# Attention two query tiles at a time: one exp, one mask and one add for a pair of tiles, and a mixer loop of 96 turns in place of 192

## The chip, the cores and the metric

The kernel runs on the 8 cores of one Trainium2 chip, each core with its own prompt of 2048 tokens and its own 4 sample tokens; the cores exchange nothing. The metric is the device time of the slowest core in microseconds (us). Three executions of the kernel before took 1949.96, 1951.91 and 2119.39 us, with a median of 1951.91 us.

## The reference, cut to what matters

One decoder layer: a half-step SwiGLU FFN, a mixer, a second half-step FFN, a final norm. The mixer adds three branches, each gated: dilated sliding-window attention (A), an HGRN2 recurrence (B), and cross attention into 256 memory tokens (C). The change touches A:

```
ATT_GROUPS = ((128, 1), (512, 4), (2048, 16))   # (window, dilation); 3 groups x 4 heads x 128
# query t reads keys t - j*dil, j = 0..window//dil; regrouped by residue mod dil this is a
# causal band over 128-query blocks that see their own block and the previous one
s = einsum(q, k) * Dh**-0.5, masked to the band;  p = exp(s - lse);  o = p @ v
# the groups' outputs are summed per head slot with weights proportional to their softmax denominators
```

The kernel keeps, for a head slot, the unnormalised sum of exp(s) v and the sum of exp(s) over all three groups, and divides at the end.

## The kernel before, in words

All activations are held transposed: features on the 128 partitions, tokens along the free axis. The program is written engine by engine in one order (`P.op`, `P.dma`): each engine runs its instructions in the order in which the program emits them, and an instruction waits on semaphores for the writers and readers of its buffers. So the order of emission is the schedule, and an instruction that waits holds up all that stands behind it on its engine.

Three stages follow each other: FFN 1 (0 to about 540 us), the mixer (540 to 1145 us), merge with the output projection and FFN 2 (to the end).

**The mixer** goes over 12 units (4 head slots s times 3 groups g, g fastest; g = 0, 1, 2 has dilation 1, 4, 16). A unit is 16 query tiles of 128. In a unit, query tile b of a strided subsequence of nb tiles (nb = 16, 4, 1) reads its own key tile and, if b > 0, the one before it. `att_tiles` gives two functions. `scores(tile)` (L623 to L640) takes a PSUM bank, does one or two 128-column matmuls (L631, L634), one exp on ACT (L637) into a buffer of `ptr`, and one multiplication by the mask on DVE (L638). `pv(tile, pt)` (L642 to L662) takes another bank, does two or four 128-column matmuls (values L645, L648; a matrix of ones for the denominators L650, L653), and puts the result into `acc`: for g = 0 a copy on ACT (L660), else an add on DVE (L662), whose place in `acc` has a step of 4 or 16 tokens.

**The loop** in `mixer` has 192 turns, one per tile. Turn gt emits, in this order: `scores(gt + 2)`; one step of `bg`, a chain of generators for the other branches (HGRN2 for the prompt, then for the samples, then the memory attention; in the last unit the samples' attention); steps of `proj`, the next unit's q, k, v projection; one step of `fins`, the division of a finished head slot; and `pv(gt)`. `proj` has 19 steps, 15 projections of 8 matmuls each (L599) and 4 steps that transpose v by four tiles (L609) and copy it out (L614 on ACT, L616 on DVE). They are spread over turns 0 to 13 of a unit: the 15 projections are through by turn 10, turns 11 to 13 have the 4 transposes, and turns 14 and 15 have no `proj` step at all. Turn 14 emits the first `scores` of the next unit.

**Buffers.** `psA` is a ring of 5 PSUM banks, taken in turn by `scores`, `pv`, each projection and each group of transposes; `psB` (2 banks) and one more bank belong to the background branches. `ptr` is a ring of 4 buffers of 256 columns. An HGRN2 pair step (`hg_pair`) goes from PE (L825) to four state updates on DVE (L830) to a copy on ACT (L844) to PE again (L838), over successive background steps.

Weights come over the POOL queue, two units ahead; outputs leave over the SP queue.

Of the kernel before, what the change touches and what calls it, by code (L numbers as in the profile page):

```python
# [194 lines left out]
def build_nc():  # L195
# [65 lines left out]
    cbf = nc.alloc_sbuf_tensor("cbf", [128, 1024], BF16)  # L261
# [10 lines left out]
    mask2 = cbf[:, 256:512]  # L272
    hmask4 = cbf[:, 512:1024]
# [15 lines left out]
    def consts():  # L289
# [18 lines left out]
        P.op(POOL, lambda e: e.tensor_copy(out=mask2, in_=t[:, 0:256]), reads=[dt_], writes=[dc])  # L308
        for j_ in range(4):
            P.op(POOL, lambda e, j_=j_: e.tensor_copy(out=cbf[:, 512 + j_ * 128:640 + j_ * 128], in_=t[:, 256:384]), reads=[dt_], writes=[dc])  # L310
# [238 lines left out]
    ptr = Ring([Buf(r2a(512)) for i in range(4)])  # L549
# [69 lines left out]
    def att_tiles(s, g, si):  # L619
# [6 lines left out]
        def scores(tile):  # L626
            b = tile % nb
            p0 = tile * 128
            w = 128 if b == 0 else 256
            sc = psA.next()  # L630
            P.op(PE, lambda e: e.matmul(sc.t[:, 0:128], lhsT=kT_[:, p0:p0 + 128], rhs=qT_[:, p0:p0 + 128], start=True, stop=True),  # L631
                 reads=[d_q_, d_k_], writes=[sc.d])
            if b > 0:
                P.op(PE, lambda e: e.matmul(sc.t[:, 128:256], lhsT=kT_[:, p0 - 128:p0], rhs=qT_[:, p0:p0 + 128], start=True, stop=True),  # L634
                     reads=[d_q_, d_k_], writes=[sc.d])
            pt = ptr.next()
            P.op(ACT, lambda e: e.activation(out=pt.t[:, 0:w], in_=sc.t[:, 0:w], func=AF.Exp, scale=SCALE), reads=[sc.d], writes=[pt.d])  # L637
            P.op(DVE, lambda e: e.tensor_tensor(out=pt.t[:, 0:w], in0=pt.t[:, 0:w], in1=mask2[:, 0:w], op=ALU.mult),  # L638
                 reads=[pt.d, dc], writes=[pt.d])
            return pt  # L640

        def pv(tile, pt):  # L642
            r, b = tile // nb, tile % nb
            ob = psA.next()
            P.op(PE, lambda e: e.matmul(ob.t[:, 0:128], lhsT=vg_[:, tile, :], rhs=pt.t[:, 0:128], start=True, stop=(b == 0)),  # L645
                 reads=[pt.d, d_v_], writes=[ob.d])
            if b > 0:
                P.op(PE, lambda e: e.matmul(ob.t[:, 0:128], lhsT=vg_[:, tile - 1, :], rhs=pt.t[:, 128:256], start=False, stop=True),  # L648
                     reads=[pt.d, d_v_], writes=[ob.d])
            P.op(PE, lambda e: e.matmul(ob.t[:, 128:256], lhsT=ones_b, rhs=pt.t[:, 0:128], start=True, stop=(b == 0)),  # L650
                 reads=[pt.d, d_one], writes=[ob.d])
            if b > 0:
                P.op(PE, lambda e: e.matmul(ob.t[:, 128:256], lhsT=ones_b, rhs=pt.t[:, 128:256], start=False, stop=True),  # L653
                     reads=[pt.d, d_one], writes=[ob.d])
            start = r + dil * 128 * b
            da = d_acc if g == 2 else [d_acc[start // 512]]
            av = acc[:, :, start:start + dil * 127 + 1:dil]
            iv = ob.t[:, 0:256].rearrange("p (a n) -> p a n", a=2)
# [643 lines left out]
    def mixer():  # L1302
        tiles = [att_tiles(s, g, u % 2) for u, (s, g) in enumerate(order)]
# [9 lines left out]
        proj, nproj, fins, pts = iter(()), 0, iter(()), {}  # L1313
        pts[0] = tiles[0][0](0)
        pts[1] = tiles[0][0](1)
        for gt in range(192):
            u, t = divmod(gt, 16)
            if t == 0:
# [25 lines left out]
            if t == 15 and order[u][1] == 2:  # L1344
# [153 lines left out]
```

How the kernel before makes its waits and increments, by code:

```python
                def body(e):  # L136
                    for rec in self.ops[eng_name]:
                        for s, k in rec["waits"]:
                            e.wait_ge(sems[s], semval[s][k])
                        inst = rec["fn"](e)
                        if rec["sig"]:
                            inst.then_inc(sems[rec["stream"]], 16 if rec["dma"] else 1)
```

## Time and profile before

| | |
|---|---|
| median of 3 executions | 1951.91 us |
| the profiled execution's own time | 1953.68 us |
| its span, slowest core (core 7) | 1952.1 us |
| spans of the 8 cores | 1941.0 to 1952.1 us |
| busy share PE, DVE, ACT, POOL | 93%, 40%, 35%, 5% |
| granted TensorE clock, mean of core 7 | 0.967 |
| PE busy and granted clock, 0 to 540 us | 515.71 us, 0.99 |
| PE busy and granted clock, 1145 to 1952 us | 782.70 us, 0.99 |

The span runs from the first to the last instruction of the slowest core, and 1.6 us of the execution's time lie around it. A clock of 1.00 is 2.4 GHz and 0.50 is 1.2 GHz; a share between them is a mean over both. A busy PE counts the time to the modelled end of its matmuls, so that two matmuls in a row overlap in the rows: what one costs is the distance of two starts.

### The profile page before, as it was taken

To read this page: it belongs to the slowest core of one execution; us is meant where nothing else is said; L and a number is where in the kernel's file an instruction comes from. 1 tells how busy PE (TensorE), PEld (TensorE's weight loads), DVE (VectorE), ACT (ScalarE), POOL (GpSimd) and SP (SyncE) were. 2 spreads that over 40 slices of the span, in tenths; PEclk is the share of its full clock that TensorE was granted. 3 is DMA by queue.
4 is the path that set the end of the run, shared out by engine and by line. 5 is a ranking of instruction groups with operands and counts; after the bars stand their busy time and mean duration, and the time that the engine had idled before them with its cause. 6 is when DMAs were issued, how large, how long until landed. Compare 5 with 4: busy or idle time off the path is not lost.

```text
span 1952.1 us, 32897 instructions; the slowest of 8 cores (1941.0 to 1952.1 us)
## 1 busy us (share of the span) xinstructions
PE 1815.7 (93%) x11247; PEld 1033.4 (53%) x11247; DVE 773.2 (40%) x1629; ACT 676.1 (35%) x1433; POOL 107.2 (5%) x208
## 2 busy tenths in 40 slices
PE   5999999999998989898988779999999999999996
PEld 2555555555555545555555445555545555555553
DVE  2232111331446757667634454444463222113322
ACT  3341101341465666575244632222243111003321
POOL 1000000100000000000000000000000000001001
PEclk8999999999998999998899979999999999999998
DMA  8678637854622315023314365342315778946653
GB/s 203 125 150 160 119 65 175 142 92 88 134 43 64 68 26 120 17 50 94 83 50 103 74 125 146 90 86 66 71 69 102 144 157 155 161 80 127 132 110 98
DMA packets 48594, 203.32 MB, mean 104 GB/s; under 512 B 7600, under 2 KB 16432, under 8 KB 42288
## 3 DMA queue, kind: packets, MB, share of 16 engines
q0 software_dynamic: 25632, 108.01, 34.0%
q1 hardware_dynamic: 22800, 93.20, 16.4%
q8 instruction: 95, 1.56, 0.3%
q14 instruction: 67, 0.55, 0.1%
HBM read 278.93 MB, written 74.24 MB: 181 GB/s over the span
## 4 chain that ended last, share of the span: by engine, by line
PE 84%; ACT 5%; DVE 5%; issue 3%; DMA 2%; POOL 0%; ACTq 0%; DVEq 0%; POOLq 0%; SPq 0%
PE ps L425 31%; PE ps L448 16%; PE ps L599 11%; PE ps L1137 8%; PE ps L1140 4%; PE ps L680 2%; PE ps L326 2%; PE ps L740 2%; PE ps L1203 1%; ACT bfr L323 1%; DMA R<-x_t 1%; PE ps L1001 1%; PE ps L631 1%; ACT R L637 0%; DMA pmk<-R 0%
## 5 line engine op out<-in xcount | busy, mean ns | idle before, releaser
L425 PE MATMUL ps<-hT,WB 128*128 128x416 bf16 (+1 forms) x3520 | 624.8, 338 | 6.5 <-DVE hT L338 6.5
L425 PEld LDWEIGHTS ps<-hT,WB 128*128 128x128 bf16 x3520 | 344.9, 98 | 277.7 <-issue 13.0
L448 PE MATMUL ps<-R,WB 128*128 128x416 bf16 (+1 forms) x1760 | 310.4, 337 | 0.0
L439 ACT ACTIVATE f32r<-ps 128x416 f32<-128x416 f32 (+1 forms) x220 | 112.3, 513 | 567.0 <-PE ps L425 537.1
L440 DVE TENSOR_TENSOR R<-ps,f32r 128x416 bf16<-128x416 f32 (+1 forms) x220 | 128.9, 586 | 435.5 <-PE ps L425 314.5
L599 PE MATMUL ps<-hT,WB 128*128 128x416 bf16 (+1 forms) x1320 | 265.3, 352 | 5.6 <-ACT R L660 5.0
L448 PEld LDWEIGHTS ps<-R,WB 128*128 128x128 bf16 x1760 | 172.2, 98 | 133.2
L1137 PE MATMUL ps<-hT,WB 128*128 128x416 bf16 (+1 forms) x960 | 188.9, 340 | 1.8 <-ACT R L1143 1.8
L599 PEld LDWEIGHTS ps<-hT,WB 128*128 128x128 bf16 x1320 | 128.9, 102 | 108.8 <-issue 24.8
L323 ACT ACTIVATE bfr<-R 128x416 bf16<-128x416 f32 (+4 forms) x185 | 98.0, 543 | 195.2 <-DVE R L454 107.7
L454 DVE SCALAR_TENSOR_TENSOR R<-ps,R 128x416 f32<-128x416 f32 x80 | 46.9, 586 | 255.5 <-PE ps L448 191.8
L1137 PEld LDWEIGHTS ps<-hT,WB 128*128 128x128 bf16 x960 | 94.3, 98 | 76.2 <-issue 4.5
L1140 PE MATMUL ps<-R,WB 128*128 128x416 bf16 (+1 forms) x480 | 103.6, 339 | 0.2 <-DVE R L671 0.2
L662 DVE TENSOR_TENSOR R<-ps,R 128x256 f32<-128x256 f32 x128 | 78.5, 613 | 37.5 <-PE ps L631 26.4
L326 PE MATMUL ps<-bfr,cbf 128*128 128x416 bf16 (+4 forms) x185 | 61.0, 352 | 34.6 <-ACT bfr L323 30.2
L338 DVE SCALAR_TENSOR_TENSOR hT<-R,vec,f32r 128x416 bf16<-128x416 f32 (+1 forms) x120 | 70.8, 641 | 44.0 <-ACT f32r L332 44.0
L637 ACT ACTIVATE R<-ps 128x128 bf16<-128x128 f32 (+1 forms) x192 | 65.8, 346 | 38.9 <-PE ps L631 20.3
L638 DVE TENSOR_TENSOR R<-R,cbf 128x128 bf16<-128x128 bf16 (+1 forms) x192 | 50.0, 261 | 62.1 <-ACT R L637 60.7
L1143 ACT ACTIVATE f32r<-ps 128x416 f32<-128x416 f32 (+1 forms) x68 | 34.9, 513 | 107.5 <-PE ps L1137 107.5
L1144 DVE TENSOR_TENSOR f32r<-ps,f32r 128x416 f32<-128x416 f32 (+1 forms) x68 | 39.8, 586 | 70.5 <-PE ps L1140 68.8
L1140 PEld LDWEIGHTS ps<-R,WB 128*128 128x128 bf16 x480 | 47.2, 98 | 37.7 <-issue 2.1
L563 ACT CAST R<-ps 128x416 bf16<-128x416 f32 (+1 forms) x96 | 48.1, 501 | 51.3 <-PE ps L599 34.6
(198 smaller groups left out, 1701.7 us busy)
## 6 DMA issues: line engine op xcount, KB each, us to landing
WB<-w1gu POOLq DMA_DIRECT2D x44, 512.0 KB, 9.9
WB<-w2gu POOLq DMA_DIRECT2D x44, 512.0 KB, 7.4
sw2v<-cw2v SPq DMA_DIRECT2D x60, 256.0 KB, 7.1
sw2k<-cw2k SPq DMA_DIRECT2D x60, 256.0 KB, 6.3
WB<-w1d POOLq DMA_DIRECT2D x16, 704.0 KB, 7.3
WB<-w2d POOLq DMA_DIRECT2D x16, 704.0 KB, 7.6
WB<-w_mrg POOLq DMA_DIRECT2D x8, 1152.0 KB, 11.0
WB<-w_att POOLq DMA_DIRECT2D x11, 768.0 KB, 8.3
```

The source lines that it names most:

```text
L323: P.op(ACT, lambda e: e.activation(out=sb.t[:, :n], in_=src, func=AF.Square, scale=scale), reads=[d_src], writes=[sb.d])
L326: P.op(PE, lambda e: e.matmul(pb.t[:, :n], lhsT=ones_b, rhs=sb.t[:, :n], start=(c == 0), stop=(c == last)), reads=[sb.d, d_one], writes=[p ...
L338: P.op(eng, lambda e: e.scalar_tensor_tensor(out=dst, in0=src, scalar=gcol[:, c:c + 1], in1=rs.t[:, :n], op0=ALU.mult, op1=ALU.mult), read ...
L425: P.op(PE, lambda e: e.matmul(p_.t[:, :n], lhsT=wv[:, c, j2 * 128:(j2 + 1) * 128], rhs=hT[:, c, t0:t0 + n], start=(c == 0), stop=(c == 7)) ...
L439: P.op(ACT, lambda e, sg=sg, pg=pg: e.activation(out=sg.t[:, :n], in_=pg.t[:, :n], func=AF.Silu), reads=[pg.d], writes=[sg.d])
L440: P.op(DVE, lambda e, sg=sg, pu=pu, j=j: e.tensor_tensor(out=act[:, j, si * 416:si * 416 + n], in0=pu.t[:, :n], in1=sg.t[:, :n], op=ALU.mult),
L448: P.op(PE, lambda e, j=j: e.matmul(pd.t[:, :n], lhsT=dv[:, j, :], rhs=act[:, j, si * 416:si * 416 + n], start=(j == 0), stop=(j == NJ - 1) ...
L599: P.op(PE, lambda e, c=c, pb=pb, kidx=kidx, n=n, t0=t0: e.matmul(pb.t[:, :n], lhsT=w3[:, kidx, c, :], rhs=hT[:, c, t0:t0 + n], start=(c == ...
L637: P.op(ACT, lambda e: e.activation(out=pt.t[:, 0:w], in_=sc.t[:, 0:w], func=AF.Exp, scale=SCALE), reads=[sc.d], writes=[pt.d])
L662: P.op(DVE, lambda e: e.tensor_tensor(out=av, in0=iv, in1=av, op=ALU.add), reads=[ob.d] + da, writes=da)
L1137: P.op(PE, lambda e, c=c, pg=pg, i=i: e.matmul(pg.t[:, :n], lhsT=gv[:, c, i, :], rhs=hT[:, c, t0:t0 + n], start=(c == 0), stop=(c == 7)), ...
L1140: P.op(PE, lambda e, c=c, pbr=pbr, bv=bv, br=br: e.matmul(pbr.t[:, :n], lhsT=bv[:, c, :], rhs=br[:, c, t0:t0 + n], start=(c == 0), stop=(c ...
```

## The change

`att_tiles` becomes `att_pairs`. A pair is query tiles t0 = 2 * pair and t0 + 1. Its score columns are sorted by key tile: columns 0 to 127 are key tile t0 - 1 against query tile t0 (left out where t0 is the first of its subsequence), columns 128 to 383 are key tile t0 against both query tiles in one 256-column matmul, columns 384 to 511 are key tile t0 + 1 against query tile t0 + 1. For g = 2 (nb = 1) there are two separate 128-column segments. One exp and one multiplication by a mask of up to 512 columns follow, then the same segments against v and against ones into the two halves of one bank, and one copy or add of 2 x 256 columns into `acc`. `ptr` has two buffers of 512 columns.

The loop has 96 turns. Turn gp emits `scores(gp + 1)`, then two times (one step of `bg`, and the `proj` steps of one old turn), one step of `fins`, and `pv(gp)`. The masks are built at the start by five copies on POOL in place of one. In the last unit the line that makes the generator of the samples' attention moves behind the loads of `kvg`; a generator emits nothing before its first step.

```diff
-    mask2 = cbf[:, 256:512]
+    mask5 = cbf[:, 768:1408]
-        P.op(POOL, lambda e: e.tensor_copy(out=mask2, in_=t[:, 0:256]), reads=[dt_], writes=[dc])
+        for j_, k_ in enumerate((1, 0, 1, 0, 0)):
+            P.op(POOL, lambda e, j_=j_, k_=k_: e.tensor_copy(out=mask5[:, j_ * 128:(j_ + 1) * 128], in_=t[:, k_ * 128:(k_ + 1) * 128]), ...)
-    ptr = Ring([Buf(r2a(512)) for i in range(4)])
+    ptr = Ring([Buf(r2a(1024)) for i in range(2)])
...
+        def parts(pair):
+            t0 = pair * 2
+            if nb == 1:
+                return [(t0, 256, 384, 0, 128), (t0 + 1, 384, 512, 128, 256)], 256, 384
+            first = [(t0 - 1, 0, 128, 0, 128)] if t0 % nb else []
+            return [(t0, 128, 384, 0, 256)] + first + [(t0 + 1, 384, 512, 128, 256)], (0 if first else 128), (0 if first else 128)
+        def scores(pair):
+            segs, lo, mlo = parts(pair)
+            p0 = pair * 256
             sc = psA.next()
+            for kt, a, b, qa, qb in segs:
+                P.op(PE, ... matmul(sc.t[:, a:b], lhsT=kT_[:, kt * 128:kt * 128 + 128], rhs=qT_[:, p0 + qa:p0 + qb], start=True, stop=True) ...)
             pt = ptr.next()
+            P.op(ACT, ... activation(out=pt.t[:, lo:512], in_=sc.t[:, lo:512], func=AF.Exp, scale=SCALE) ...)
+            P.op(DVE, ... tensor_tensor(out=pt.t[:, lo:512], in0=pt.t[:, lo:512], in1=mask5[:, mlo:mlo + 512 - lo], op=ALU.mult) ...)
...
+            for base, wt in ((0, None), (256, ones_b)):
+                for i, (kt, a, b, qa, qb) in enumerate(segs):
+                    P.op(PE, ... matmul(ob.t[:, base + qa:base + qb], lhsT=vg_[:, kt, :] if wt is None else wt, rhs=pt.t[:, a:b],
+                        start=(i == 0 or nb == 1), stop=True, skip_group_check=True), ...)
...
-        for gt in range(192):
+        pt = pairs[0][0](0)
+        for gp in range(96):
+            u, p = divmod(gp, 8)
...
+            here = pt
+            if gp + 1 < 96:
+                u2, p2 = divmod(gp + 1, 8)
+                if p2 == 0:
                     run(proj)
-                pts[gt + 2] = tiles[u2][0](t2)
-            next(bg, None)
-            while nproj * 14 < 19 * (t + 1) and nproj < 19:
-                next(proj, None)
-                nproj += 1
+                pt = pairs[u2][0](p2)
+            for k in range(2):
+                next(bg, None)
+                while nproj * 14 < 19 * (2 * p + k + 1) and nproj < 19:
+                    next(proj, None)
+                    nproj += 1
             next(fins, None)
-            tiles[u][1](t, pts.pop(gt))
+            pairs[u][1](p, here)
```

## Rows read from the trace of the kernel before

**Rows 1.** The page's first line.
```profile
span 1952.1 us, 32897 instructions; the slowest of 8 cores (1941.0 to 1952.1 us)
```

**Rows 2.** Windows, mixer: stretch, length, busy us per engine, granted clock, DMA share.
```profile
540.00:1145.00 605.00, 517.27 (x3861) 310.99 (x3862) 350.71 (x899) 339.17 (x822) 22.78 (x43) 0.92 0.33 68
```

**Rows 3.** Windows of 12 us behind five of the eleven unit changes.
```profile
590.00:602.00 12.00, 9.35 (x62) 6.20 (x63) 7.38 (x26) 7.69 (x19) 0.00 (x0) 0.58 0.37 79
772.00:784.00 12.00, 8.86 (x64) 5.63 (x65) 7.49 (x20) 5.64 (x13) 0.00 (x0) 0.72 0.55 100
826.00:838.00 12.00, 8.93 (x54) 5.11 (x51) 8.94 (x25) 6.59 (x15) 0.00 (x0) 0.72 0.32 59
878.00:890.00 12.00, 8.08 (x51) 4.75 (x52) 5.41 (x12) 6.04 (x17) 0.00 (x0) 0.57 0.10 22
921.00:933.00 12.00, 9.59 (x64) 5.72 (x65) 8.78 (x27) 6.69 (x14) 0.00 (x0) 0.58 1.02 177
```

**Rows 4.** PE's waits, 550 to 1085 us: total us, times, longest.
```profile
PE ps L631 <- DVE R L616: 8.9, 7, 2.1
...
PE ps L631 <- DVE R L565: 6.2, 6, 2.6
...
PE ps L645 <- DVE R L638: 3.3, 1, 3.3
...
PE ps L838 <- ACT R L844: 1.9, 3, 1.1
```

**Rows 5.** Timeline of one unit change: start, length, engine, line, operation [idle before].
```profile
879.68 0.82 ACT L774 ACTIVATE R<-R,vec 128x512 f32<-128x512 f32 x1
...
883.20 0.42 DVE L616 COPY R<-ps 128x512 bf16<-128x512 bf16 x1
...
883.77 0.27 PE L645 MATMUL ps<-R 128*128 128x128 bf16 x1 [3.31 <-DVE R L638]
```

**Rows 6.** Timeline, PE, matmuls of 128 and of 256 columns in a row.
```profile
1009.35 0.22 PE L634 MATMUL ps<-R 128*128 128x128 bf16 x1
1009.40 1.04 PE L973 MATMUL ps<-R,WB 128*128 128x256 bf16 x8
1010.27 1.48 PE L599 MATMUL ps<-hT,WB 128*128 128x388 bf16 x8
```

**Rows 7.** Groups by shape, 500 to 1150 us: count, busy us, mean ns, idle before.
```profile
L662 DVE TENSOR_TENSOR R<-ps,R 128x256 f32<-128x256 f32 x128 | 78.5, 613 | 37.5 <-PE ps L631 26.4 <-PE ps L634 9.7 <-PE ps L650 0.6
...
L637 ACT ACTIVATE R<-ps 128x256 bf16<-128x256 f32 x108 | 42.5, 396 | 14.8 <-PE ps L634 14.8
...
L638 DVE TENSOR_TENSOR R<-R,cbf 128x256 bf16<-128x256 bf16 x108 | 31.1, 288 | 55.4 <-ACT R L637 54.8
...
L660 ACT COPY R<-ps 128x256 f32<-128x256 f32 x64 | 24.0, 375 | 7.6 <-DVE R L671 2.9 <-PE ps L634 2.2 <-PE ps L653 1.5
L637 ACT ACTIVATE R<-ps 128x128 bf16<-128x128 f32 x84 | 23.4, 282 | 24.1 <-PE ps L631 20.3 <-PE ps L1111 3.5
...
L638 DVE TENSOR_TENSOR R<-R,cbf 128x128 bf16<-128x128 bf16 x84 | 18.9, 226 | 6.6 <-ACT R L637 5.9 <-ACT R L874 0.3
L759 ACT ACTIVATE R<-ps 128x512 f32<-128x512 f32 x32 | 18.9, 590 | 9.5 <-PE ps L680 7.1 <-DVE hT L338 2.2
...
L671 DVE TENSOR_TENSOR R<-R 128x512 bf16<-128x512 f32 x14 | 9.7, 691 | 19.6 <-ACT R L670 19.6
```

**Rows 8.** The same view, the recurrence's state update and copy.
```profile
L830 DVE SCALAR_TENSOR_TENSOR R<-R,ps 128x128 f32<-128x128 f32 x128 | 35.8, 342 | 5.3 <-PE ps L825 3.9 <-ACT R L844 1.3
...
L844 ACT CAST R<-R 128x512 bf16<-128x512 f32 x32 | 19.9, 621 | 18.9 <-DVE R L830 18.8
```

**Rows 9.** Chain of waits, last unit: start, length, what.
```profile
1131.31 7.72 DMA R<-kvg
```

**Rows 10.** Timeline, POOL at the start.
```profile
15.85 1.55 POOL L310 CAST cbf<-R 128x128 bf16<-128x128 f32 x4
...
18.80 0.58 POOL L1230 DMA_DIRECT2D WB<-w1gu  x1 [1.18 <-DMA WB<-w1gu]
```

More of the change, by code:

```diff
@@ L307, in consts @@
         P.op(POOL, lambda e: e.memset(t[0:64, 320:384], 0.0), writes=[dt_])
-        P.op(POOL, lambda e: e.tensor_copy(out=mask2, in_=t[:, 0:256]), reads=[dt_], writes=[dc])
+        for j_, k_ in enumerate((1, 0, 1, 0, 0)):
+            P.op(POOL, lambda e, j_=j_, k_=k_: e.tensor_copy(out=mask5[:, j_ * 128:(j_ + 1) * 128], in_=t[:, k_ * 128:(k_ + 1) * 128]), reads=[dt_], writes=[dc])
         for j_ in range(4):
-            P.op(POOL, lambda e, j_=j_: e.tensor_copy(out=cbf[:, 512 + j_ * 128:640 + j_ * 128], in_=t[:, 256:384]), reads=[dt_], writes=[dc])
+            P.op(POOL, lambda e, j_=j_: e.tensor_copy(out=cbf[:, 256 + j_ * 128:384 + j_ * 128], in_=t[:, 256:384]), reads=[dt_], writes=[dc])
         P.op(POOL, lambda e: e.memset(vec[:, 57:64], 0.0), writes=[dc])
@@ L635, in scores @@
                      reads=[d_q_, d_k_], writes=[sc.d])
             pt = ptr.next()
-            P.op(ACT, lambda e: e.activation(out=pt.t[:, 0:w], in_=sc.t[:, 0:w], func=AF.Exp, scale=SCALE), reads=[sc.d], writes=[pt.d])
-            P.op(DVE, lambda e: e.tensor_tensor(out=pt.t[:, 0:w], in0=pt.t[:, 0:w], in1=mask2[:, 0:w], op=ALU.mult),
+            P.op(ACT, lambda e: e.activation(out=pt.t[:, lo:512], in_=sc.t[:, lo:512], func=AF.Exp, scale=SCALE), reads=[sc.d], writes=[pt.d])
+            P.op(DVE, lambda e: e.tensor_tensor(out=pt.t[:, lo:512], in0=pt.t[:, lo:512], in1=mask5[:, mlo:mlo + 512 - lo], op=ALU.mult),
@@ L639, in scores, with pv @@
                  reads=[pt.d, dc], writes=[pt.d])
             return pt
-        def pv(tile, pt):
-            r, b = tile // nb, tile % nb
+        def pv(pair, pt):
+            segs, lo, mlo = parts(pair)
             ob = psA.next()
[L645 to L654, printed above, removed]
-            start = r + dil * 128 * b
-            da = d_acc if g == 2 else [d_acc[start // 512]]
-            av = acc[:, :, start:start + dil * 127 + 1:dil]
-            iv = ob.t[:, 0:256].rearrange("p (a n) -> p a n", a=2)
@@ new lines, in pv @@
+            for base, wt in ((0, None), (256, ones_b)):
+                for i, (kt, a, b, qa, qb) in enumerate(segs):
+                    P.op(PE, lambda e, kt=kt, a=a, b=b, qa=qa, qb=qb, base=base, wt=wt, i=i: e.matmul(
+                        ob.t[:, base + qa:base + qb], lhsT=vg_[:, kt, :] if wt is None else wt, rhs=pt.t[:, a:b],
+                        start=(i == 0 or nb == 1), stop=True, skip_group_check=True), reads=[pt.d, d_v_, d_one], writes=[ob.d])
+            t0 = pair * 2
+            r, b = t0 // nb, t0 % nb
@@ L659, in pv @@
+            start = r + dil * 128 * b
+            iv = ob.t[:, :].rearrange("p (a n) -> p a n", a=2)
+            if g == 2:
+                da = d_acc
+                av = acc.rearrange("p a (i r) -> p a r i", r=16)[:, :, r:r + 2, :]
+                iv = ob.t[:, :].rearrange("p (a r i) -> p a r i", a=2, r=2)
+            else:
+                da = d_acc[start // 512:(start + dil * 255) // 512 + 1]
+                av = acc[:, :, start:start + dil * 255 + 1:dil]
             if g == 0:
@@ L1302, in mixer @@
     def mixer():
-        tiles = [att_tiles(s, g, u % 2) for u, (s, g) in enumerate(order)]
+        pairs = [att_pairs(s, g, u % 2) for u, (s, g) in enumerate(order)]
         bg = chain(hgrn_prompt(), hgrn_sample(), mem_all())
@@ L1330, in mixer @@
                         load_kvg(i)
-            if gt == 180:
+                    bg = chain(delay(4), att_sample())
+            if gp == 90:
                 pre_m.append(load_mrg(0))
-            if gt + 2 < 192:
-                u2, t2 = divmod(gt + 2, 16)
-                if t2 == 0:
+            here = pt
+            if gp + 1 < 96:
+                u2, p2 = divmod(gp + 1, 8)
+                if p2 == 0:
                     run(proj)
-                pts[gt + 2] = tiles[u2][0](t2)
-            next(bg, None)
-            while nproj * 14 < 19 * (t + 1) and nproj < 19:
-                next(proj, None)
-                nproj += 1
+                pt = pairs[u2][0](p2)
[4 more added lines that the diff above has]
+                    nproj += 1
             next(fins, None)
-            tiles[u][1](t, pts.pop(gt))
-            if t == 15 and order[u][1] == 2:
+            pairs[u][1](p, here)
+            if p == 7 and order[u][1] == 2:
                 if u == 2:
```

25 lines of the change are left out of this document (7 added, 18 removed).

## The prediction

> **What bounds the kernel now.** I read first the page's head: the span is 1952.1 us [rows 1]. Next the windows by stage. The two FFN stages keep PE busy at a clock of 0.99; the mixer, 605 us long, falls short: PE busy 517 us at a granted clock of 0.92, with DVE at 351 us (58%) and ACT at 339 us (56%) [rows 2]. So PE bounds the mixer too, and neither of the engines that the change unloads does, taken over the stage. A gain can only come from places where PE waits for them. I then looked for these places: the clock in windows of 10 us, and PE's waits. Both lead to the unit changes. Behind five of the eleven the clock falls to its lower level (1.2 GHz) for about 10 us: in the five windows it is 0.58, 0.72, 0.72, 0.57, 0.58 [rows 3]; 12 us times what is missing to 1 gives 5.0 + 3.4 + 3.4 + 5.2 + 5.0 = 22 us, an upper figure, as PE also idles there. PE's waits of the attention lines are put down mostly to evacuations: 8.9 us in 7 waits on L616 (v's transposes), 6.2 us in 6 on L565 (projections), one of 3.3 us [rows 4]. The timeline of that one shows why. Turns 11 to 15 have no projection, so little PE work is left, while the background branch runs on; ACT is busy without a break up to L774 at 879.7, DVE's chain behind it ends with L616 at 883.6, and only then does PE get a bank [rows 5]. So at a unit's end ACT and DVE bound the kernel, for a few microseconds, and the clock then makes it dearer.
>
> **The change, part by part.** The sum is made against the profiled execution, 1953.7 us (span 1952.1 plus 1.6 around it), 1.8 us above the median of 1951.9.
>
> *PE's own work.* Columns stay the same. Score matmuls go from 31 to 23 in a g = 0 unit, from 28 to 20 for g = 1, and stay at 16 for g = 2; four units of each, three sets (scores, values, ones): 192 fewer of 900. Two 128-column matmuls start 0.05 to 0.06 us apart, eight of 256 columns take 0.87 us, 0.109 each [rows 6]. Two for one saves at most 0.01 us, 192 times: 0 to 2 us, and I take **-0.5**.
>
> *ACT.* Exp takes 0.396 us for 256 columns, 0.282 for 128; the copy 0.375; 512 columns from PSUM take 0.590 [rows 7]. A g = 0 pair goes from 2 x 0.396 + 2 x 0.375 = 1.54 to 2 x 0.59 = 1.18, a full g = 1 pair from 0.79 to 0.59, a g = 2 pair from 0.56 to 0.40. Over 96 pairs about -23 us of 339.
>
> *DVE.* The mask takes 0.226 us for 128 columns and 0.288 for 256 [rows 7], 0.062 more per 128, so 0.41 for 512: 0.16 less per pair, -16 us. The add of 2 x 256 is not in the trace. It lies between 0.69 (a contiguous add of 512, L671) and 1.23 (twice 0.613, L662) [rows 7]. The present add of 256 with its step of 4 or 16 is almost as dear as the contiguous 512, so its cost is per element; with the mask's fixed 0.226 - 0.062 = 0.164 it is 0.164 + 2 x 0.449 = 1.06. That saves 0.17 per pair, 64 pairs, -11 us; with 0.69 it would be -35. The Trainium skill, SBUF — State Buffer, section "Door 1: The DMA port swizzle", speaks against the change here: SBUF is read in lines of 16 bytes and each new line costs extra, so that a step of four fp32 elements makes each element pay, and pairing saves none of that. By that rule the sum holds as it stands; if the penalty were paid once per instruction, DVE would be unloaded by 24 us more, and the term for the unit ends below would be up to 4 us larger.
>
> *What of this lies on the path.* In mid-unit PE's projections cover ACT and DVE; the saving is worth nothing there. At a unit's end two and a half pairs fall into the stretch without projections: ACT gets 0.4 (g = 2) to 0.9 us (g = 0) shorter, DVE 0.4 to 0.8. The engine that ends last counts, some 0.8 us per end, eleven ends: **-9** (0 if the background chain's handoffs set the end; -18, the three waits of rows 4 on L616, L565 and L638 together, if all go).
>
> *Banks.* The old order takes 4 banks for attention and 2.7 for projections per two tiles, the new one 2 + 2.7. The ring of 5 so comes round after 1.06 double turns in place of 0.75, 40% later. At the end, the bank of the second transposes is now taken by `pv` of the pair and the last one only by the next unit's first projection; in the old order the last `pv` waited for it. Part of this is already in the 9; mid-unit waits on L565 are a separate part: **-4** (0 to -6.2). `ptr` with two buffers adds no wait: the exp of pair gp + 1 needs `pv(gp - 1)`, which stands before its own `scores` on PE.
>
> *The clock.* Shorter stalls at the ends should spare one of the five dips, **-4** (0 to -22).
>
> *What the change adds.* The two background steps of a turn now follow each other with one or two projections between them and no attention; the longer gap is between turns. Whatever hands over from one step to the next has about 0.3 us less time at every second handover. PE's waits of this sort are small now (L838 on L844: 1.9 us, 3 times [rows 4]) but the chain L830 (4 x 0.28) plus L844 (0.62) is 1.7 us [rows 8] against steps about 3 us apart. I take **+3** (0 to +24, below). Behind a waiting L838 stand the projections and `pv`, thus everything on PE.
>
> *The last unit* has no projection; its samples' attention runs four items per turn in place of two, but it waits for `kvg` loads that are issued as buffers come free (7.7 us of the chain [rows 9]). A faster start meets that load: 0 (-2 to +2). No load or store is moved past another on SP or POOL; the weights of the merge are asked for at the same tile.
>
> *POOL at the start* gets five mask copies of 0.39 for one of two tiles, about +1.4 us; behind them stands a load of FFN weights that had 1.2 us to spare [rows 10]. 0 (0 to +0.5).
>
> Sum: -0.5 - 9 - 4 - 4 + 3 = -14.5, so 1939.2 for the profiled execution and 1937.4 against the median: **1938 us**.
>
> **The rivals.**
>
> *A, the clock dips go.* All five dips follow stalls at unit ends, and shorter stalls may leave the clock alone. For it: the stall of 3.3 us [rows 4] ends with a bank that the new order doesn't need yet. Against: ACT's chain up to L774 in that stretch [rows 5] belongs to the background and stays. Time: 1938 + 4 - 22 = 1920, and 1910 with all waits of rows 4 gone. The Trainium skill, TensorE: Matmul & The Clock Gate, section "HAM oscillation — how this bites in real kernels", has the same mechanism: idle gaps of PE put it back to the lower clock, and it pays this after every gap. By that rule the trace agrees in that each of the five windows follows a stall.
>
> *B, background steps back to back.* Place: HGRN2's handovers inside a turn, L825 to L830 to L844 to L838. Price: 72 double turns (nine units until HGRN2 is through) times 0.33 us, the six matmuls of attention that lay between two steps = 24 us. It decides once the queues on DVE or ACT ahead of the 1.7 us chain exceed the gap, some 1 us of other work, and lumps of 0.6 (exp, copy) and 1.06 (add) can be that. Against: waits of this sort are hardly there now. Time: 1938 - 3 + 24 = 1959, slower than before.
>
> *C, the change does nothing on the path.* The ends are set by the background chain, the evacuations wait for it as before, dips included: 1951, with -0.5 from PE alone.
>
> **How the numbers follow.** Forecast 0.40 (1930 to 1946 by its own bounds on ends, banks and clock), A 0.25, B 0.15, C 0.20. The range takes in A down to 1910 and B at 1959, each with 2 to 3 us for a run's scatter, and leaves out what two cases together could do: 1908 to 1962. Two per cent, 39 us, is about what a measurement of this kernel tells from no change: faster than 1913 needs A with nearly all waits gone, 0.12; slower than 1991 needs B at every handover and new dips, 0.03; within, 0.85.
>
> **What would show it.** The rows of L637 and L638 with 96 instructions in place of 192 at about 0.59 and 0.41 for the full pairs; L662's with 64 at 1.06 (0.69 would show the per-element price wrong). PE's waits on L616 and L565 at attention lines smaller; if they are the same, C. The clock behind the unit changes: 1.00 in more than one of the five windows is A. Waits at L838, L326 and L819 grown by over 10 us are B. The forecast is wrong if the mixer's length changes by under 5 us or over 30, or if FFN stages change at all.

## The result and the profile after

The changed kernel takes **1919.49 us** (median of four executions, 1918.51 to 1921.48) against 1950.62 (median of three) for the kernel before on the same chip: a ratio of 0.9841 (95% interval 0.9821 to 0.986), 31 us less. That is within 2%, as forecast, and inside the range, but more than twice the forecast gain of 14.5 us; it is the time of rival A (1920). In some executions of several kernels one half of the chip, or two of its cores, ran at a lower clock; the times, ratios and rows here and below are those of the other executions, or for E13 those of the half that was not touched.

The profiled execution took 1921.48 us. The page's head and two groups of it (what the change made of the add, and PE's projections):

```profile
span 1919.7 us, 31734 instructions; the slowest of 8 cores (1910.7 to 1919.7 us)
...
PE 1795.8 (94%) x11055; PEld 1022.7 (53%) x11055; DVE 753.8 (39%) x1469; ACT 665.1 (35%) x1305; POOL 108.3 (6%) x212
...
L600 PE MATMUL ps<-hT,WB 128*128 128x416 bf16 (+1 forms) x1320 | 253.3, 343 | 4.1 <-DVE R L617 3.2
...
L671 DVE TENSOR_TENSOR R<-ps,R 128x512 f32<-128x512 f32 x64 | 68.4, 1069 | 20.4 <-PE ps L654 13.6
```

Next the windows, with the columns of [rows 2]: first the three stages, then the 12 us behind the same five unit changes as in [rows 3]. Each window begins at the same distance from the first of the unit's two copies of v on DVE (L616 before, L617 after) as its counterpart, within 0.5 us.

```profile
0.00:540.00 540.00, 514.53 (x2900) 284.26 (x2901) 144.34 (x254) 144.46 (x259) 43.75 (x96) 0.99 0.67 131
540.00:1113.00 573.00, 499.27 (x3680) 301.10 (x3678) 332.72 (x742) 329.08 (x695) 23.11 (x44) 0.95 0.35 72
1113.00:1919.00 806.00, 781.96 (x4479) 437.35 (x4477) 276.77 (x475) 191.57 (x351) 41.48 (x73) 0.99 0.54 113
...
589.00:601.00 12.00, 9.11 (x102) 6.56 (x100) 7.88 (x25) 10.16 (x21) 0.00 (x0) 1.00 0.40 83
756.00:768.00 12.00, 9.16 (x67) 6.05 (x67) 8.05 (x18) 5.17 (x11) 0.08 (x1) 0.72 0.50 98
806.00:818.00 12.00, 9.70 (x81) 6.00 (x79) 8.43 (x20) 7.33 (x15) 0.00 (x0) 1.00 0.40 72
854.00:866.00 12.00, 7.82 (x49) 4.48 (x50) 6.85 (x13) 7.00 (x14) 0.00 (x0) 0.72 0.19 43
893.00:905.00 12.00, 9.06 (x86) 5.85 (x83) 10.19 (x27) 8.48 (x17) 0.00 (x0) 1.00 1.00 166
```

Three things are to be seen. The whole gain lies in the mixer: 573 us in place of 605 [rows 2]. It splits into 18.0 us less busy PE (517.27 to 499.27) and 14.0 us less idle PE (87.7 to 73.7). And on the profiled core the clock is 1.00 in three of the five windows, all of which were below it, and 0.72 in the other two.

Not every stretch at the lower clock belongs to a unit change. The longest that is left in the changed kernel, 13.7 us from 921.0, lies outside these windows:

```profile
917.00:924.00 7.00, 5.80 (x30) 3.89 (x30) 4.55 (x15) 0.00 (x0) 0.00 (x0) 0.79 0.10 37
924.00:931.00 7.00, 7.00 (x31) 5.27 (x30) 3.56 (x11) 0.89 (x2) 0.00 (x0) 0.50 0.12 41
...
919.82 1.02 PE L906 MATMUL ps<-R 128*128 128x1 f32 x8 [1.20 <-DVE R L899]
```

PE is busy nearly all the time there and in the 8 us ahead of it has one gap, of 1.20 us. Among its work are HGRN2's sample steps: eight matmuls of one column (L906) and eight that use 4 rows (L893) at a time. The kernel before has such a stretch at the same steps, 10.2 us from 953.7. What brings it on is not shown.

PE's waits, 550 to 1060 us (total us, times, longest), the longest row and those that answer [rows 4]:

```profile
PE ps L610 <- ACT R L564: 8.5, 6, 3.3
...
PE ps L654 <- ACT R L669: 3.8, 1, 3.8
PE ps L600 <- DVE R L617: 3.2, 1, 3.2
...
PE ps L847 <- ACT R L853: 2.2, 3, 0.9
PE ps L654 <- DVE R L617: 2.0, 2, 1.1
...
PE ps L640 <- DVE R L671: 1.1, 3, 0.6
...
PE ps L600 <- DVE R L566: 0.8, 1, 0.8
```

With a row of 1.0 and one of 0.6 that are left out, the waits of the attention's matmuls (L640, L654) come to 8.5 us; those of L631 and L645, eight rows of which [rows 4] has the three longest, came to 24.6. The waits for L565, the projections' evacuation, are nearly gone (L566: 0.8). HGRN2's handover (L847 on L853) is 2.2 us in 3 waits against 1.9 in 3. One wait has grown: the transposes (L610) read the v that ACT copies out of the last projections (L564), which is no matter of banks. The row of the kernel before, 550 to 1085 us:

```profile
PE ps L609 <- ACT R L563: 3.5, 4, 1.1
```

The groups by shape, 500 to 1150 us (count, busy us, mean ns), answer [rows 7] and [rows 8]:

```profile
L671 DVE TENSOR_TENSOR R<-ps,R 128x512 f32<-128x512 f32 x64 | 68.4, 1069 | 20.4 <-PE ps L654 13.6 <-PE ps L640 6.7
...
L644 ACT ACTIVATE R<-ps 128x512 bf16<-128x512 f32 x44 | 26.6, 604 | 7.1 <-PE ps L640 7.0
...
L853 ACT CAST R<-R 128x512 bf16<-128x512 f32 x32 | 19.9, 621 | 9.5 <-DVE R L839 9.5
L645 DVE TENSOR_TENSOR R<-R,cbf 128x512 bf16<-128x512 bf16 x44 | 18.6, 423 | 19.8 <-ACT R L644 19.6
L669 ACT COPY R<-ps 128x512 f32<-128x512 f32 x32 | 18.6, 581 | 5.8 <-PE ps L654 2.7 <-PE ps L600 1.1 <-DVE R L680 0.9
```

The prices came out as worked out: add 1.069 (1.06 forecast), exp 0.604 (0.59), mask 0.423 (0.41), copy 0.581.

Last, the unit change of [rows 5] in the timeline (start, length, engine, line, operation, idle before):

```profile
854.91 0.26 PEld L654 LDWEIGHTS ps<-R 128*128 128x128 bf16 x3
854.96 0.38 PE L654 MATMUL ps<-R 128*128 128x256 bf16 x3
...
855.89 0.81 ACT L783 ACTIVATE R<-R,vec 128x512 f32<-128x512 f32 x1
...
856.14 0.59 PE L640 MATMUL ps<-R 128*128 128x256 bf16 x3 [0.57 <-ACT R L615]
...
859.41 0.42 DVE L617 COPY R<-ps 128x512 bf16<-128x512 bf16 x1
...
859.97 1.55 PE L600 MATMUL ps<-hT,WB 128*128 128x416 bf16 x4 [3.25 <-DVE R L617]
```

This stall did not go. The chain L783 to L617 is as long as before (3.9 us), and the wait of 3.3 us has moved from `pv` to the next unit's first projection. The clock falls at this change still, and does so ahead of the stall: at 856.2 us, the stall beginning at 856.7.

### The profile page after: what moved, and what is told of

Read it like the earlier page. It is cut to its first block, busy times and chain, and to the rows that moved or that the text cites. A ratio compares the mean times of both kernels' runs of the same rounds, so it can differ in the third digit from the quotient of the medians.

```text
span 1919.7 us, 31734 instructions; the slowest of 8 cores (1910.7 to 1919.7 us)
## 1 busy us (share of the span) xinstructions
PE 1795.8 (94%) x11055; PEld 1022.7 (53%) x11055; DVE 753.8 (39%) x1469; ACT 665.1 (35%) x1305; POOL 108.3 (6%) x212
## 4 chain that ended last, share of the span: by engine, by line
PE 85%; ACT 5%; DVE 4%; issue 3%; DMA 2%; POOL 0%; ACTq 0%; DVEq 0%; POOLq 0%; SPq 0%
PE ps L426 32%; PE ps L449 16%; PE ps L600 12%; PE ps L1146 9%; PE ps L1149 4%; PE ps L689 2%; PE ps L327 2%; PE ps L749 2%; PE ps L654 1%; PE ps L1212 1%; ACT bfr L324 1%; DMA R<-x_t 1%; PE ps L1010 1%; PE ps L640 1%; DMA pmk<-R 1%
## 5 line engine op out<-in xcount | busy, mean ns | idle before, releaser
L426 PE MATMUL ps<-hT,WB 128*128 128x416 bf16 (+1 forms) x3520 | 625.1, 338 | 6.5 <-DVE hT L339 6.5
L449 PE MATMUL ps<-R,WB 128*128 128x416 bf16 (+1 forms) x1760 | 310.4, 337 | 0.0
L600 PE MATMUL ps<-hT,WB 128*128 128x416 bf16 (+1 forms) x1320 | 253.3, 343 | 4.1 <-DVE R L617 3.2
L1146 PE MATMUL ps<-hT,WB 128*128 128x416 bf16 (+1 forms) x960 | 188.9, 340 | 1.5 <-ACT R L1152 1.5
L1149 PE MATMUL ps<-R,WB 128*128 128x416 bf16 (+1 forms) x480 | 103.5, 338 | 0.3 <-DVE R L680 0.3
L327 PE MATMUL ps<-bfr,cbf 128*128 128x416 bf16 (+4 forms) x185 | 60.1, 347 | 32.9 <-ACT bfr L324 30.6
L671 DVE TENSOR_TENSOR R<-ps,R 128x512 f32<-128x512 f32 x64 | 68.4, 1069 | 20.4 <-PE ps L654 13.6
L564 ACT CAST R<-ps 128x416 bf16<-128x416 f32 (+1 forms) x96 | 48.1, 501 | 52.9 <-PE ps L600 43.4
L1212 PE MATMUL ps<-R,WB 128*128 128x416 bf16 (+1 forms) x320 | 61.1, 336 | 0.0
L566 DVE CAST R<-ps 128x416 bf16<-128x416 f32 (+1 forms) x84 | 48.6, 579 | 25.0 <-PE ps L600 24.7
```

Source lines behind the costliest of these rows:

```text
L327: P.op(PE, lambda e: e.matmul(pb.t[:, :n], lhsT=ones_b, rhs=sb.t[:, :n], start=(c == 0), stop=(c == last)), reads=[sb.d, d_one], writes=[p ...
L426: P.op(PE, lambda e: e.matmul(p_.t[:, :n], lhsT=wv[:, c, j2 * 128:(j2 + 1) * 128], rhs=hT[:, c, t0:t0 + n], start=(c == 0), stop=(c == 7)) ...
L449: P.op(PE, lambda e, j=j: e.matmul(pd.t[:, :n], lhsT=dv[:, j, :], rhs=act[:, j, si * 416:si * 416 + n], start=(j == 0), stop=(j == NJ - 1) ...
L600: P.op(PE, lambda e, c=c, pb=pb, kidx=kidx, n=n, t0=t0: e.matmul(pb.t[:, :n], lhsT=w3[:, kidx, c, :], rhs=hT[:, c, t0:t0 + n], start=(c == ...
L1146: P.op(PE, lambda e, c=c, pg=pg, i=i: e.matmul(pg.t[:, :n], lhsT=gv[:, c, i, :], rhs=hT[:, c, t0:t0 + n], start=(c == 0), stop=(c == 7)), ...
L1149: P.op(PE, lambda e, c=c, pbr=pbr, bv=bv, br=br: e.matmul(pbr.t[:, :n], lhsT=bv[:, c, :], rhs=br[:, c, t0:t0 + n], start=(c == 0), stop=(c ...
```

## The experiments

Four theories. **L**: the new loop's order by itself gains. **U**: merged instructions unload ACT and DVE at the units' ends. **R**: fewer banks taken from the ring of 5 let it come round later, and PE stops waiting for evacuations. **S**: shorter stalls spare the clock. The table has what is used below: the median, with the number of executions behind it where they are two; the ratio to the kernel before, timed beside it (without an interval where it is a ratio of medians worked out here); the mixer of the slowest core, from the windows view (540 us to span less 807; idle is length less PE busy); and the time at the lower clock, the mean of the cores, summed from the clock records from 540 us up to the long stretch (27 us and more) that every kernel has in its last unit.

| kernel | median us | ratio (95%) | mixer, PE busy, PE idle, us | low clock, us |
|---|---|---|---|---|
| before | 1950.6 | 1 | 605, 517.3, 87.7 | 63.6 |
| after | 1919.5 | 0.9841 (0.9821 to 0.986) | 573, 499.3, 73.7 | 36.3 |
| E1 loop alone | 1968.1 | 1.0085 (1.0065 to 1.0105) | 618, 515.5, 102.5 | 50.8 |
| E2 ACT, DVE split | 1930.7 (2) | 0.9892 (0.9863 to 0.992) | 582, 502.5, 79.5 | 44.8 |
| E3 banks passed over | 1947.1 | 0.9982 (0.9971 to 0.9993) | 600, 508.4, 91.6 | 47.4 |
| E4 scores in the middle | 1938.0 | 0.9928 (0.9906 to 0.9951) | 588, 511.2, 76.8 | 62.7 |
| E5 old loop, shared banks | 1984.5 | 1.0175 (1.0156 to 1.0193) | 636, 526.9, 109.1 | 86.2 |
| E6 old loop, further ahead | 1947.0 | 0.9981 (0.9971 to 0.9991) | 597, 514.4, 82.6 | 55.0 |
| E7 v first | 1918.4 | 0.9827 (0.9806 to 0.9848) | 570, 500.6, 69.4 | 32.0 |
| E8 ring of 4 | 1930.7 | 0.9894 (0.9874 to 0.9913) | 582, 501.7, 80.3 | 41.8 |
| E9 ring of 4, filled | 1933.1 | 0.9908 (0.9891 to 0.9925) | 584, 521.8, 62.2 | 30.3 |
| E10 passed over mid-unit | 1940.0 | 0.9941 (0.9923 to 0.9959) | 590, 503.8, 86.2 | 46.9 |
| E11 `pv` spread | 1944.5 | 0.9967 | 597, 510.3, 86.7 | 43.9 |
| E12 exp split | 1919.8 (2) | 0.9841 | 571, 497.1, 73.9 | 31.1 |
| E13 before, ring of 4 | | 1.009 | 619, 522.6, 96.4 | 70.0 |
| E14 v first, two banks | 1928.2 (2) | 0.9884 | 580, 498.8, 81.2 | 52.9 |

**E1, the loop alone.** The new loop of 96 turns with the old matmuls, exps, masks, copies and adds, one tile after the other.

```diff
+        def two(sc_pv):
+            sc1, pv1 = sc_pv
+            return (lambda p: [sc1(2 * p), sc1(2 * p + 1)]), (lambda p, pts: [pv1(2 * p, pts[0]), pv1(2 * p + 1, pts[1])])
+        pairs = [two(att_tiles(s, g, u % 2)) for u, (s, g) in enumerate(order)]
```

> The new loop of 96 turns with the old operations: each turn emits scores of two tiles, two background steps with their projection steps, then pv of two tiles, each tile with its own bank, exp, mask and add as before. Theory L (the order of the loop is what counts: exp and mask stand ahead of two background steps in ACT's and DVE's queues, so pv no longer waits for them at a unit's end): most of the 32 us is kept, 1919 to 1930 us, and the clock behind the unit changes near 600, 840 and 930 us stays at 1.00. Theory U (fewer and shorter instructions on ACT and DVE) and theory R (fewer banks taken from the ring) both expect the gain to be lost: 1940 to 1955 us, with the dips back.

1968 us: the loop alone costs 17. No theory had said so. PE is 14.8 us longer idle than before, its waits go to lines that hardly waited then:

```profile
PE ps L600 <- DVE R L566: 11.7, 11, 3.5
...
PE ps L600 <- ACT R L564: 4.8, 11, 1.0
...
PE ps L632 <- ACT R L615: 4.1, 7, 1.0
```

The timeline of PE in E1 shows one of the eleven:

```profile
704.06 1.58 PE L600 MATMUL ps<-hT,WB 128*128 128x416 bf16 x8
705.48 0.22 PE L646 MATMUL ps<-R 128*128 128x128 bf16 x1
...
706.09 0.22 PE L635 MATMUL ps<-R 128*128 128x128 bf16 x1
706.14 0.28 PE L839 MATMUL ps<-R 128*128 128x64 bf16 x4
708.26 1.57 PE L600 MATMUL ps<-hT,WB 128*128 128x416 bf16 x8 [1.84 <-DVE R L566]
```

A projection ends at 705.5; two `pv` and two `scores` take four banks in the 0.66 us to 706.14; the next projection wants the fifth, and that is the bank of the projection just done, which DVE has yet to copy out. L is refuted, and R takes its form: what matters is how many banks PE takes in a lump.

**E2, ACT and DVE split.** The pair's matmuls in one bank each, but exp, mask and output per tile.

```diff
+            for x, y, ds in spans(True):
+                P.op(ACT, ... activation(out=pt.t[:, x:y], in_=sc.t[:, x:y], func=AF.Exp ...)
+            for x, y, ds in spans(True):
+                P.op(DVE, ... tensor_tensor(out=pt.t[:, x:y], ...)
...
+            for h in range(2):
+                ... av = acc[:, :, start:start + dil * 127 + 1:dil]   # copy or add of 2 x 128
```

> The changed kernel, with exp, mask and copy or add done tile by tile again (192 of each, of the old widths), while matmuls, banks and loop stay as changed. Theory U (unloading ACT by 23 and DVE by 27 us ends the stalls at unit ends sooner, and so keeps the clock up): 1940 to 1952 us. Theories L (loop order) and R (banks): 1919 to 1927 us, only ACT and DVE busier.

Merging on ACT and DVE is worth 11 us of the 31 (1930.7 against 1919.5), so U is a part. Against E1, with the same instructions on ACT and DVE, the pair's matmuls and their two banks in place of four are worth 37 us: PE idles 23.0 us less.

**E3, banks passed over.** The changed kernel skips one bank of the ring before each `scores` and `pv`, so that the ring comes round as soon as with four banks per pair. Every instruction is the same.

```diff
+            psA.next()
             sc = psA.next()
...
+            psA.next()
             ob = psA.next()
```

> The changed kernel, where each scores and each pv passes over one bank of the ring ahead of the one it takes, so that a pair moves the ring on by four places as two tiles did before. Theory R (the ring of 5 comes round later, so projections and pv wait less for evacuations): at least half of the gain is lost, 1935 to 1950 us, and PE's waits on evacuations at L600, L640 and L654 come back (over 10 us more). Theories U and L: 1918 to 1925 us.

28 us of the 31 are lost. In the mixers of the profiled executions it is 27: 17.9 of idle PE and 9.1 of busy PE. The mixer's row and the waits of E3:

```profile
540.00:1140.00 600.00, 508.35 (x3663) 300.33 (x3663) 332.83 (x738) 330.51 (x694) 23.04 (x43) 0.94 0.33 68
...
PE ps L600 <- DVE R L566: 11.9, 11, 3.5
...
PE ps L641 <- ACT R L615: 6.4, 12, 1.3
...
PE ps L600 <- ACT R L564: 4.5, 11, 1.0
```

They are E1's rows almost to the digit (11.7 in 11, 4.8 in 11), though ACT and DVE have the merged, shorter work. What E1 paid for and the change removed is the ring. R is shown for the new loop.

**E4, scores in the middle.** `scores(gp + 1)` stands between the two background steps.

```diff
+            for k in range(2):
+                if k == 1 and gp + 1 < 96:
+                    ... pt = pairs[u2][0](p2)
                 next(bg, None)
```

> The changed kernel with scores(gp + 1) emitted between the two background steps of a turn instead of ahead of both. It puts attention between all background steps again and makes exp and mask stand behind one background step more. Rival B of the prediction (handovers between background steps that follow each other directly cost time): faster than the changed kernel by 2 to 10 us, 1910 to 1918. Theory L (exp and mask must stand early): slower, 1922 to 1940 us. Theories U and R: within 3 us of 1919.

Rival B's cause, background steps back to back, is removed here, and the kernel is 19 us slower, not faster. PE idles only 3.1 us more but is busy 11.9 more: low clock goes from 36.3 to 62.7 us, half of which is 13.2. The windows behind the first of the unit changes:

```profile
589.00:601.00 12.00, 9.12 (x69) 5.98 (x67) 7.91 (x26) 7.74 (x15) 0.00 (x0) 0.62 0.40 83
```

0.62 where the changed kernel has 1.00. The edit also cuts the lead of exp and mask over `pv`, as theory L had it, but what makes the kernel slower is not settled: the wait ahead of this fall is one of the background, on DVE, and PE's waits of `pv` on the mask (L654 on L645) come to 0.2 us in the whole stretch.

```profile
PE ps L815 <- DVE R L839: 4.9, 4, 2.0
```

In the changed kernel this row is 0.8 us, in one wait.

**E5, old loop with shared banks.** Before, with two tiles' scores in one bank, and two tiles' `pv`.

```diff
+        def half(kind, tile):
+            if tile % 2 == 0:
+                held[kind] = psA.next()
+            return held[kind], held[kind].t[:, (tile % 2) * 256:(tile % 2) * 256 + 256]
```

> The kernel before, with its old loop and its old operations tile by tile; only two adjacent tiles now share a bank of the ring, one in columns 0 to 255 and the other in 256 to 511, for scores and for pv, so that two tiles take two banks and not four. Theory R (banks taken per pair are what most of the gain is made of): 1925 to 1940 us against 1952. Theory RL (the banks only cost what the new loop's lumps made scarce, and the old loop had enough): 1946 to 1953 us.

Slower by 34 us, and no test of R: the second tile's matmuls must wait until the first's result in the same bank has been copied out.

```profile
PE ps L651 <- ACT R L666: 19.8, 12, 8.4
PE ps L651 <- DVE R L668: 13.2, 12, 2.8
```

Sharing a bank saves one only if both halves are written before either is read, and that is what the change's single copy or add does.

**E6, old loop with scores three tiles ahead.** The next unit's projections so end one turn earlier.

```diff
-            if gt + 2 < 192:
+            if gt + 3 < 192:
...
-            while nproj * 14 < 19 * (t + 1) and nproj < 19:
+            while nproj * 13 < 19 * (t + 1) and nproj < 19:
```

> The kernel before with scores three tiles ahead of pv instead of two (its four exp buffers just allow it; the next unit's projections end one turn earlier). Theory L (exp and mask must stand earlier in ACT's and DVE's queues): 1935 to 1945 us. Theory R: within 4 us of 1952, as a bank more is held.

4 us faster than before: the longer lead from `scores` to `pv`, which the change has too, is worth little.

**E7, v first.** The changed kernel with all v projections ahead of q and k, the transposes between them, and the next unit's first `scores` behind the last `pv`, so that the units' ends hold projections.

```diff
+        new = [(one, ti, 2) for ti in range(NG)]
+        for ti in range(NG):
+            new += [(one, ti, 0), (one, ti, 1)] + ([(tr, ti - 1)] if ti else [])
```

> The changed kernel with the next unit's projections in another order: v of all five token groups first, then q and k with the four transposes between them, spread over 15 half turns instead of 14, and the next unit's first scores after pv of the last pair. A unit's end then has projections to cover ACT and DVE. Theory S (PE starves at unit ends, and the clock falls behind that): the low clock near 767 and 866 us goes, and 1900 to 1914 us. Against it (the background chain sets the ends, or the first scores now wait for the last q and k evacuations): 1917 to 1930 us.

It beats the kernel before, and ties with the changed one: the 1900 to 1914 us of theory S were not reached. Idle PE falls by 4.3 us more, the time by less than a run's scatter.

**E8, a ring of 4**, and **E13, the same in the kernel before.**

```diff
-    psA = Ring(banks[0:5])
+    psA = Ring(banks[0:4])
```

> The changed kernel with a ring of 4 banks in place of 5 (one bank lies idle). Theory R (the ring still comes round too early at unit ends, and its length is worth what the change gained): 1930 to 1955 us. Theory RL (pairs left the ring with room to spare): 1918 to 1923 us.

> The kernel before with a ring of 4 banks in place of 5, loop and operations unchanged. Theory R (the ring's length, counted in the work between two uses of a bank, bounds the old loop too, at 5 to 6.7 banks for two tiles): 1965 to 1990 us, more than the 11 us that the fourth bank cost the changed kernel. If the old loop had banks to spare: 1950 to 1956 us.

The fifth bank is worth 11 us in the changed kernel and about 17 in the old one (cores 0 to 3: the slowest takes 1965.7 us in the median of three executions, 1948 to 1949 in the kernel before). The old loop leans harder on the ring, by some 6 us.

**E9, filled.** E8 with two idle matmuls of 512 columns, into the freed bank, in each half turn without projections.

```diff
+                if u < 11 and p in (5, 6, 7) and 2 * p + k > 10:
+                    for _ in range(2):
+                        P.op(PE, ... matmul(banks[4].t[:, 0:512], lhsT=ones_b, rhs=hmask4, start=True, stop=True) ...)
```

> The same ring of 4, and in each unit but the last two matmuls of 512 columns, whose result nobody reads, into the idle bank ahead of each of the last five background steps (0.43 us of PE each, 24 us over all ends if none of it fell into idle time). Theory S (the clock falls because PE stands idle at unit ends): the falls behind unit changes go, low clock in the mixer down by 10 us or more against the ring of 4 without them, and the time within +10 and -10 us of it. If the falls stay, their cause is something else, and the time is 10 to 24 us above the ring of 4.

As S said, the low clock shrinks, from 41.8 to 30.3 us; the time does not (1933.1 against 1930.8). The two mixers, E8's and then E9's:

```profile
540.00:1122.00 582.00, 501.73 (x3633) 302.40 (x3666) 331.52 (x737) 328.94 (x695) 22.86 (x43) 0.94 0.34 70
```

```profile
540.00:1124.00 584.00, 521.75 (x3772) 308.60 (x3769) 330.38 (x736) 327.88 (x691) 22.87 (x43) 0.95 0.34 69
```

PE is busy 20.0 us more and idle 18.0 less: the filler took the place of idle time. So idle time at the units' ends brings part of the low clock, and the higher clock was no gain here, because the idling did not go but was filled. The Trainium skill, TensorE: Matmul & The Clock Gate, section "HAM oscillation — how this bites in real kernels", says the first of these, that gaps bring the lower clock; this case's rows agree with it (41.8 to 30.3 us). The sum of idle time does not set the low clock, though: E1 idles for 102.5 us and has 50.8 at the lower clock, E4 idles for 76.8 and has 62.7. And 13.7 of the 37.5 us that E9's profiled core still has lie at HGRN2's sample steps (from 927.8 us), filler or not.

**E10, passed over in mid-unit alone** (6 of 16 places: `scores` of pairs 2 to 4, `pv` of 1 to 3).

```diff
+            if pair in (2, 3, 4):
+                psA.next()
...
+            if pair in (1, 2, 3):
+                psA.next()
```

> As the run that passes over banks, but only in turns 1 to 3 of each unit, away from the unit's change (6 of its 16 places). Theory R at unit ends (banks are scarce only where projections and transposes meet a unit's change): 1918 to 1924 us. If banks count everywhere: 3 of 8 of the 28 us, 1927 to 1933 us.

Some 20 of E3's 28 us come from these six places. Its waits:

```profile
PE ps L600 <- DVE R L566: 7.4, 9, 2.0
```

The ring is as scarce among the projections as at the units' ends. That it matters at the ends alone is refuted, and so is the forecast's sentence that in mid-unit the projections cover ACT and DVE: they do not, where a projection itself waits for a bank.

**E11, `pv` spread.** E1 with each tile's `pv` behind its own background step: same instructions, same four banks per turn, no lump.

```diff
-            next(fins, None)
-            pairs[u][1](p, here)
+                next(fins, None)
+                pairs[u][1](p, k, here)
```

> The run of the new loop with the old operations, changed in one point: pv of the first tile of a turn stands after the first background step and pv of the second after the second, as before, while both scores still stand at the turn's start. Theory R, in the form that the runs so far leave (four banks taken within 1 us of PE work bring the ring of 5 back to the last projection's bank before that is evacuated): the lump is broken up, the loss of 16 us goes, 1940 to 1953 us, and PE's waits at L600 on L566 and L564 fall by 8 us or more. Theory H (the two background steps next to each other cost the 16 us): gone as well by half, 1955 to 1962 us. If neither: 1964 to 1970 us.

1944.5 us, 24 below E1. The row that made up most of E1's loss shrinks from 11 waits to 2:

```profile
PE ps L600 <- DVE R L566: 4.6, 2, 2.4
```

The edit also puts attention between the two background steps again (theory H of the expectation). H expected half of the loss back, 1955 to 1962 us; the whole of it is back, and E4, which parts the steps and leaves the banks alone, is slower. That speaks for the banks, though this run alone does not part the two.

**E12, exp split alone**, one mask and one output.

```diff
+            for x, y, ds in spans(True):
+                P.op(ACT, ... activation(out=pt.t[:, x:y], ...)
+            for x, y, ds in spans(False):
+                P.op(DVE, ... tensor_tensor(out=pt.t[:, x:y], ...)
```

> The changed kernel with only the exp done tile by tile (ACT about 17 us busier), mask and copy or add for the pair. Theory U on ACT (ACT ends the unit changes, so its load carries the 11 us of the split run): 1926 to 1931 us. If DVE's mask and add carry it: 1919 to 1923 us.

No loss: 1919.67 and 1919.89 us against 1919.49, and PE's idle time (73.9) is that of the changed kernel. ACT's exps are busy for 57.1 us in place of 48.8, 8 us more and not the 17 expected, because two exps in a row overlap in the rows. So E2's 11 us are not the exp's alone: they take the mask or the copy and add, and which of them is open.

**E14, v first with two banks for the transposes**, eight tiles per bank and one copy of 1024 columns on DVE.

```diff
+            if q4 % 2 == 0:
+                tr_b.append(psA.next())
...
+                iv = tpv2[:, 0:1024].rearrange("p (i n) -> p i n", i=8)
```

> The order with v first, and its transposes in two banks of eight tiles each in place of four banks of four, with one evacuation of 1024 columns each. Theory R: two banks fewer per unit, 1908 to 1917 us. If banks are no longer scarce there: within 3 us of 1918.7; slower if the evacuation of 1024 columns holds DVE up.

10 us slower than E7, with two banks fewer per unit. One bank is held until a single later copy (core 2):

```profile
PE ps L599 <- DVE R L618: 15.2, 5, 7.8
```

It is not the number of banks that counts but when the one that comes round is free.

## Why the prediction was right and wrong

*PE's own work.* 192 matmuls fewer, as counted (11247 to 11055). Their price of 0.5 us can't be told apart here.

*ACT and DVE at the units' ends, -9.* About right in size: E2 gives back 11. By place it is less sure: ACT's exp, which the forecast counted in, is worth nothing by itself (E12), and the one end that the forecast read closely kept its stall. The price per element of the add was right to 1%: 1.069 us for 512 strided elements, twice 0.613 less the fixed part. The line rule of the Trainium skill's SBUF — State Buffer, section "Door 1: The DMA port swizzle", as the prediction used it, agrees with that; that the lines are the reason is not shown, as no contiguous add of this kind was run.

*The reading of [rows 5].* It was off in two points, and rival A leaned on both. The row puts the end of the 3.3 us down to the mask (L638, done at 883.75), not to a bank; the mask and the copy of v (L616, done at 883.62) both stood behind DVE's chain. And the stall did not bring the fall of the clock: that came at 878.6, behind gaps of 1.0 and 1.1 us, and the stall began at 880.5. PE alone, in the kernel before (stretch, length, busy us, granted clock, DMA share, GB/s):

```profile
876.80:878.50 1.70, 0.64 (x13) 1.00 1.00 221
878.50:880.20 1.70, 1.12 (x12) 0.53 0.36 81
880.20:881.90 1.70, 0.26 (x3) 0.50 0.00 0
```

*Banks, -4 (0 to -6.2).* **This step failed.** It bounded what a longer ring could give by the waits on L565 that the old trace showed [rows 4]. E3 puts the banks at 28 us with every instruction unchanged, and E10 finds some 20 of them in mid-unit, where the forecast had put its 4 and no more. Two things were missed. First, the loop's new order isn't free: it lumps four banks' worth of attention between two projections and costs 17 us by itself (E1), by waits that the old trace doesn't show because the old order spread them; spread again, the loss is gone (E11). The change pays for the lump by halving its banks, so the waits to price were those of the new loop with old banks, not those of the old loop. Second, in the old loop the ring was short already, though the waits for it are put down to attention lines at the units' ends (L631, L645: 24.6 us): E13 loses more by a bank than E8 (17 us against 11).

*The clock, -4 (0 to -22).* Mis-sized, as a consequence. One of five dips was to go; three went, and low clock fell from 63.6 to 36.3 us in the mean of eight cores. At half speed that is at most 13.7 us, and 17.1 between the two profiled cores (71.7 and 37.5), which is nearly all of the 18.0 us less busy PE. By place, then: the forecast's waits, -9 - 4 + 3 = -10, stand against 14 us less idle PE, and its clock, -4, against up to 18. By cause, E3 shows that all of the idle part (17.9 us come back) and half of the busy part (9.1 of 18.0) hang on the banks. E9 shows part of the low clock to be an effect of idling at the units' ends.

*What the change adds, +3 (0 to +24).* Not to be seen: HGRN2's handovers wait 2.2 us against 1.9, the waits on L326 (L327 after) went from 12.2 to 9.1, and the edit that takes the back-to-back steps apart (E4) costs 19. (The 0.28 us for each L830 is the distance of two in a row; [rows 8] has 0.342 as the length of one.) Rival B is refuted by its own sign; C too, since the waits on L565 went.

*Rival A* gave the time, and its sign (1.00 in more than one of the five windows) is there. That the time fits is in part luck: A has 22 us from the clock and about 10 from waits, where the profiled cores have at most 17 and 14. Its reason, shorter stalls at the units' ends, is half the story: E10 has the banks at work in mid-unit, and the stall of [rows 5] that A counted on is still there, 3.25 us long, before another instruction. "Against: ACT's chain stays" was right for that unit change.

*Costs of nothing.* PE's first projection of the mixer starts at 504.5 us in the mean of eight cores and at 504.6 after, and from the last copy of v to the end it is 862.3 us and 861.6. So POOL's masks at the start and the last unit's samples cost nothing that shows. By the forecast's own sign ("by under 5 us or over 30") the mixer's 32 us were beyond it.

*Open.* The parts don't add: 28 (E3) and 11 (E2) are more than 31; that a merged evacuation also frees its bank sooner would explain it, but no run shows that. Shared banks in the old loop with one evacuation for two tiles weren't tried, so R is shown in the new loop and, by E13, only in kind in the old one.

## What to carry to other kernels

When an order of work is changed, price the resources that are taken in turn (banks, buffers) in the new order: list which acquisition comes ring-length places after each, and whether that buffer's reader will be done. Waits seen in the old order are no upper bound for what fewer banks are worth, because the new order can make waits that the old one never had. An experiment that skips a place in the ring, with all instructions unchanged, puts a price on the ring in one run.

## What the runs showed of the hardware

Filling PE's idle stretches with idle matmuls raised the granted clock (low clock 41.8 to 30.3 us, E8 to E9) and bought no time, as the filler held PE for 20 us. A stretch at the lower clock also came while PE was busy nearly throughout, at HGRN2's steps with matmuls of one column (13.7 us from 921.0 in the changed kernel, one gap of 1.20 us ahead of it). Two exps in a row cost ACT less than two single ones: split in E12, they are busy for 57.1 us, while their single lengths add up to 66. One copy of 1024 bf16 columns from PSUM takes DVE 0.683 us (E14's L618), against 0.42 for 512, and still lost, by the time its bank was held.
